# A hybrid decoder step: the first running sequence enters the mixer's projection at half slot 26 in place of 29, the attention norm moves into its last half slots, and output tile 0 precedes the first scores

## The chip, the cores and the metric

The kernel runs on one core of one Trainium2 chip. The metric is device time in microseconds (us) of one execution. The engines are PE (TensorE; PEld is its weight load), DVE (VectorE), ACT (ScalarE), POOL (GpSimd) and SP (SyncE, whose queue issues most DMAs). They run their own instruction streams and meet at semaphores.

## The reference, cut to what matters

One layer is a macaron block over 256 prompt tokens and 8 running sequences of 8 new tokens each (320 tokens together, width 2048):

```python
x += 0.5 * SwiGLU(RMSNorm(x))
x += Mixer(RMSNorm(x))
x += 0.5 * SwiGLU(RMSNorm(x))
```

The mixer projects its input once, and splits the result into two head groups:

```python
q, gates, rows, hq, hk, hv, log_f, og = project(xn, w_in)
o_att = nsa_core(...)        # compressed, selected and window branches, gated
o_hg, s_T = hgrn2_chunked(hq, hk, hv, log_f, s0)   # chunks of 64 tokens
a = rms_norm(o_att, attn_gain)
h = rms_norm(o_hg, hg_gain) * silu(og)
y = concatenate([a, h]) @ w_out
```

Prompt and running sequences share the weights. A running sequence also attends to 1024 cached tokens: its compressed scores give the blocks to select, the softmax of each branch is weighted by a gate, and the values are summed over all three branches. The attention norm needs the attention output of all sequences (a sum over 1024 channels of each token).

## The kernel before, in words

All matmuls on weights are fp32 products made of three fast ones: a weight tile is split into a high part `whi` (ACT, a copy) and a low part `wlo` (DVE, a subtraction), the activations likewise, and PE sums `whi*xh + whi*xl + wlo*xh`. There are two buffers of `whi` and `wlo`.

The stages in time are: the compressed branch of the cached tokens, the first SwiGLU (`FFN1`), the mixer's input projection (`pe_in`, `act_in`, `dve_in`, `sync_in`), the mixer's end with the output projection (the rest of `mix_pe`, `mix_act`, `mix_dve`, `mix_pool`, `mix_sync`), and the second SwiGLU.

**The input projection** is 53 weight tiles, a = 0 to 52. PE works each tile in two halves of 8 k-tiles (24 matmuls of 320 columns a half, L746 to L748). Tile a and half give the half slot `half_slot(a, half) = 2*(a - 21) + half` (L851), so an even half slot is a tile's half 0 and an odd one its half 1. All the attention work is written by hand into these half slots: before each half, PE issues `pe_att`, `pe_sample` and `pe_values_turned` of the half slot, and ACT and DVE have loops with the same half slots. On DVE each iteration begins with the eviction of the last tile (`in_evict`, L759) and the low part of the next one (`in_lo`, L731), which waits for ACT's high part (`in_hi`, L726), which waits for the last tile's end; then come the half slots' own pieces:

```python
                if a:
                    in_evict(dve, a - 1)
                if a + 1 < N_IN:
                    in_lo(dve, a + 1)
...
                for half in range(2):
...
                    dve_att(dve, link, half_slot(a, half))
                    dve_sample(dve, link, half_slot(a, half))
```

*Prompt attention* has eight units n = 0 to 7 (two blocks of 128 queries, four groups; odd n has 256 keys, even n 128). Unit n starts at half slot `START[n]` (L1133) and takes a step a half slot: steps 0 and 1 scores (PE L1161 to L1163, DVE adds the bias L1250 and takes the maxima), step 2 + i the exponentials on ACT (i is 0 for even n, 1 for odd), the next step the probabilities on DVE (`dve_att_probs`, L1271 to L1281), then PE transposes them (L1177, L1180; it waits for `a_p`, L1170), and at step 6 + 2i the values (L1195).

*The running sequences* start at half slot `S0` (L1303) and take four half slots each, overlapped by one sequence: `sample_piece(hs) = divmod(hs - S0, 4)` gives sequence `it` and piece. Piece 0: PE's first scores of `it` (L1325, L1313); DVE's compressed maximum (L1476 to L1479), `scaled(it - 1)`, the weighting of the last sequence's probabilities (L1522 to L1533, ends with `s_p`), and the shares of `it` (L1484 to L1486). Piece 1: PE transposes the weighted rows of `it - 1` (`turn`, L1349; its first waits for `s_p`) and sums the shares over groups; DVE takes the window's maximum. Piece 2: two more transposes, the importance of the blocks, the selection (L1503 to L1517). Piece 3: PE's values of `it - 1` (L1366, 52 matmuls), DVE's copies of the output (`outputs`, L1552). SP reloads keys after `s_sc` of the sequence before and values after `s_pv`, in the same loop as the weight tiles (`sync_in`).

The HGRN2 gates follow from half slot `GATES` = 60: transposes of its values (L1655), sigmoids and logarithms on ACT, running sums on DVE (L1639, `h_cum`).

**The mixer's end.** ACT squares the attention output in two buffers and PE sums the squares (`act_att_squares` L1685, `pe_att_sums` L1693), ACT takes the root, DVE the reciprocal and eight scalings (`dve_att_scale`, L1701), ACT copies them into `xh` (L1706) and POOL forms `xl` (L1710). The HGRN2 chunks and the output projection's 32 half tiles then run in 20 beats: on an even beat the scores of a chunk (`pe_hgrn_scores`, L1757, transposes L1764), on an odd one its results (L1777 to L1784), from beat 10 a head of the running sequences each (`pe_head`, L1902, L1911), from beat 12 the sum of a head's squares (L1949). `OUT_AT` says which beat has which output tile (`pe_out`, L1742 to L1744; weights `ohi` L1719 and `olo` L1723, eviction `dve_out_evict` L1731). The decays of a chunk are subtractions on DVE (`dve_decays`, L1825 to L1829), exponentials on ACT (L1792 to L1801) and products on DVE (`dve_decayed`, L1843 to L1848); the scores wait for these.

Of the kernel before, what the change touches and what calls it, by code (L numbers as in the profile page):

```python
# [20 lines left out]
P = 128  # L21
D = 2048
KT = D // P
TP, NB, TS = 256, 8, 8
T = TP + NB * TS
# [10 lines left out]
HG = 8  # L36
# [50 lines left out]
def build(nc, io, scr):  # L87
    ctx = ExitStack()
    with ctx:
# [142 lines left out]
        ks_ = at("ks", 66.125, [P, 2, HG, 64])  # L232
        osq = at("osq", 70.125, [P, 2, T])
        ort = at("ort", 72.625, [P, T])
        vt = at("vt", 92.125, [P, 3, HG * P])
# [613 lines left out]
        def pe_in(pe):  # L849
            pe.sem_inc(s["s_pv"], 1)  # L850
            pe.sem_inc(s["s_sc"], 1)  # L851
            for a in range(N_IN):
                if a == 1:
                    pe_norm(pe, 1)
                if a == 3:
                    pe.wait_ge(s["g_sig"], 2)
                    for i in range(2):
                        tr = pe.transpose(bank[7][:, i * 48:(i + 1) * 48], gsig[:, i * P:(i + 1) * P], ident[0:48, 0:48])
                    tr.then_inc(s["g_tr"], 1)
                if a in SUM_AT:  # L860
                    pe_sums(pe, SUM_AT[a])
                if a in ROW_AT:
                    pe_rows(pe, ROW_AT[a])
                if 8 <= a < 10:
                    pe_compress(pe, 0, a - 8)
                if a == 10:
                    pe.wait_ge(s["nrt"], 2)
                    pe_compress_second(pe, 8, 0, hcp, w2p, 16)
                if 10 <= a < 12:
                    pe_compress(pe, 1, a - 10)  # L870
                if a == 11:
                    pe_compress_norm(pe, 4, 16, kq_p)
                if a == 13:
                    pe.wait_ge(s["c_rs"], 5)
                    pe_compress_second(pe, 9, 1, hcp, w2p, 16)
                for half in range(2):
                    pe_att(pe, half_slot(a, half))
                    pe_sample(pe, half_slot(a, half))
                    pe_values_turned(pe, half_slot(a, half))
                    in_matmuls(pe, a, half)  # L880
            pe_sample(pe, half_slot(N_IN, 0))

        def act_in(act):
            for a in range(N_IN):
# [30 lines left out]
                for half in range(2):  # L915
                    act_att(act, half_slot(a, half))
                    act_sample(act, half_slot(a, half))
                    for idx in turned_values(half_slot(a, half))[0:1]:
                        act_values_turned(act, idx)
                    act_gates(act, half_slot(a, half))  # L920

        def act_bound(act):
# [15 lines left out]
        def dve_in(dve, link):  # L938
            dve.sem_inc(s["s_add"], 1)
            dve.sem_inc(s["s_o"], 1)  # L940
            for a in range(N_IN + 1):
# [21 lines left out]
                for half in range(2):  # L963
                    for idx in turned_values(half_slot(a, half))[1:2]:
                        dve_values_turned(dve, idx)
                    if half_slot(a, half) == GATES + 4:
                        dve_gates(dve, link, GATES + 4)
                    dve_att(dve, link, half_slot(a, half))
                    dve_sample(dve, link, half_slot(a, half))
                    if half_slot(a, half) < GATES + 4:  # L970
                        dve_gates(dve, link, half_slot(a, half))

        def pool_in(pool):
# [43 lines left out]
        def sync_in(sp):  # L1017
            for a in range(N_IN):
# [11 lines left out]
                if a == 19:  # L1030
# [6 lines left out]
                    sync_bias(sp, 1)  # L1037
                if a in (26, 30):
                    k = (a - 26) // 4
                    sp.wait_ge(s["a_add"], 8 * k + 8)  # L1040
                    sync_bias(sp, 2 + k)
                if a == 27:
                    sync_sample_bias(sp)
                if a == 33:
                    sp.wait_ge(s["a_add"], 24)
                    sync_window_keys(sp, 0)
                if a == 37:
                    sp.wait_ge(s["a_tr"], grp0[7])
                    sync_keys(sp, 0)
                if a >= 39 and a % 2:  # L1050
                    b = (a - 37) // 2
                    sp.wait_ge(s["s_sc"], b + 1)
                    sync_window_keys(sp, b)
                    sync_keys(sp, b)
                if a >= 40 and a % 2 == 0:
                    sync_values(sp, (a - 40) // 2)
            sync_values(sp, NB - 1)

# [22 lines left out]

        OUT_AT = {**{b: b for b in range(11)}, 12: 11, 14: 12, 17: 13, 18: 14, 19: 15}
        BEAT_OF = {i: b for b, i in OUT_AT.items()}
# [12 lines left out]
        def mix_sync(sp):  # L1096
# [10 lines left out]
            for b in range(BEATS):  # L1107
# [7 lines left out]
                if b in OUT_AT and OUT_AT[b] + 5 < N_OUT:  # L1115
                    i = OUT_AT[b]
                    if i == 0:
                        out_load(sp, 4)
                    out_load(sp, i + 5)
            for i in range(21, N_OUT):  # L1120
# [5 lines left out]
        UNITS = [(i, g) for g in range(G) for i in range(2)]  # L1126
        START = [8 * (n // 2) + 3 * (n % 2) - 2 for n in range(8)]
        grp0 = [0]
# [173 lines left out]

        S0 = 29  # L1303

# [163 lines left out]
        def dve_sample(dve, link, hs):  # L1468
# [85 lines left out]

            if hs == S0 - 9:
                dve.wait_ge(s["bb_ld"], 16 * 3 * HEADS)
# [49 lines left out]

        GATES = 60

# [71 lines left out]

        def act_att_squares(act):
            for x in range(8):
                if x >= 2:
                    act.wait_ge(s["o_ss"], x - 1)
                act.activation(osq[:, x % 2, :], mixed(x), ACT.Square).then_inc(s["o_sq"], 1)  # L1685
# [151 lines left out]
        def dve_decayed(dve, link, c):  # L1837

            for k in range(parts(c)):
# [4 lines left out]
                dve.tensor_tensor(d, d, hk[:, :, CH * c:CH * c + d.shape[2]], ALU.mult).then_inc(s["h_mul2"], 1)  # L1844
            dve.wait_ge(s["h_exp2"], 2 * c + 1)
            dve.tensor_tensor(ks_[:, c % 2], ks_[:, c % 2], hk[:, :, chunk(c)], ALU.mult).then_inc(s["h_ks"], 1)
# [121 lines left out]
        def mix_pe(pe):  # L1968
            pe_in(pe)
            pe.wait_ge(s["ev"], EV_IN)  # L1970
            pe.wait_ge(s["s_o"], 4 * NB + 1)
            pe_att_sums(pe)
            pe.wait_ge(s["hv_eva"], 3)
            pe.wait_ge(s["hv_evd"], 3)
            for b in range(BEATS):
                if b < 2 * (NC + 1):
# [13 lines left out]
        def mix_act(act):  # L1990
            act_in(act)
            act_out(act, 0)
            act.wait_ge(s["s_o"], 4 * NB + 1)
            act_att_squares(act)
            act.wait_ge(s["h_cum"], HG)
            act_decays(act, 0)
            act_carried(act, 0)
            for x in range(8):
                act_mixed_hi(act, x)
            for b in range(BEATS + 1):  # L2000
                if b in OUT_AT:
# [28 lines left out]
        def mix_dve(dve):  # L2030
            link = Chain(dve, s["dve_chain"])
            dve_in(dve, link)
            link(dve.memset(am[:, :, :], 0.0))
            dve_out(dve, 0)
            dve.wait_ge(s["h_cum"], HG)
            dve_decays(dve, 0)
            dve_att_scale(dve)
            dve_decayed(dve, link, 0)
            for b in range(BEATS):
                if b < 2 * NC:  # L2040
# [4 lines left out]
                if b in OUT_AT:  # L2045
                    i = OUT_AT[b]
                    if i:
                        dve_out_evict(dve, i - 1)
                    dve_out(dve, i + 1)
# [266 lines left out]
```

## Time and profile before

| what | us |
|---|---|
| median of 3 runs | 2978.03 (2975.53 to 2979.44) |
| profiled execution, its own time | 2977.91 |
| its span, first to last instruction | 2976.1 |
| mixer's input projection with half slots | about 1190 to 1762 |
| handover and beats | about 1762 to 1980 |

| engine | busy, share of span |
|---|---|
| PE | 2914.7 us, 98% |
| DVE | 1478.0 us, 50% |
| ACT | 969.4 us, 33% |
| POOL | 130.5 us, 4% |

The mean granted TensorE clock is 0.976 of 2.4 GHz. How to read it: times in rows are from the start of the span. A timeline row is the start, the duration, engine, line, operation, and what it writes and reads; a bracket at its end is the idle time of the engine before it and what ended that. Matmuls are pipelined, so successive ones start closer together (0.147 us for 320 columns) than one lasts (0.31 us). A row of stretches gives the length, the busy time of each engine with its instructions, the granted clock (1.00 is 2.4 GHz, 0.50 is 1.2 GHz), the DMA share and GB/s.

### The profile page before, as it was taken

What the parts mean: (1) busy time and instruction counts of PE and PEld (TensorE: products, weight loads), DVE (VectorE), ACT (ScalarE), POOL (GpSimd) and SP (SyncE); (2) the same over time, 40 slices, a digit from 0 to 9 for tenths busy, and PEclk for the clock granted to TensorE, in tenths of its full rate; (3) what the DMA queues carried; (4) which work ended last, traced back from release to release, by engine and by line L of the source; (5) the groups of instructions that cost most, each with busy time, mean ns of one, the idle gap of its engine ahead of it and who ended that gap; (6) DMA issues with size and microseconds to landing.
All of it is one profiled execution on the core that took longest, in us unless ns stands there. A gap on an engine that the chain in (4) does not pass through costs nothing.

```text
span 2976.1 us, 46764 instructions
## 1 busy us (share of the span) xinstructions
PE 2914.7 (98%) x18952; PEld 2760.0 (93%) x18952; DVE 1478.0 (50%) x1828; ACT 969.4 (33%) x1097; POOL 130.5 (4%) x193
## 2 busy tenths in 40 slices
PE   8999999999999999999999989999999999999999
PEld 5788999999999999998888878789999999999999
DVE  4424444434444444456566667575444434444433
ACT  3423232222232334334332253234333223222222
POOL 2110000000000000110000000120000000000000
PEclk9999999999999999999999997789999999999999
DMA  8364555455455454542336651335545455455454
GB/s 214 100 196 121 147 155 155 127 151 173 142 155 145 127 166 142 199 159 101 104 119 212 213 170 55 112 114 163 154 142 151 125 146 172 146 150 154 116 149 139
DMA packets 637320, 437.45 MB, mean 147 GB/s; under 512 B 20109, under 2 KB 621901, under 8 KB 629661
## 3 DMA queue, kind: packets, MB, share of 16 engines
q1 hardware_dynamic: 634210, 419.13, 47.0%
q0 software_dynamic: 2608, 13.71, 1.5%
q10 hardware_dynamic: 380, 2.93, 0.3%
q8 instruction: 83, 1.36, 0.2%
q14 instruction: 39, 0.32, 0.0%
HBM read 422.33 MB, written 21.65 MB: 149 GB/s over the span
## 4 chain that ended last, share of the span: by engine, by line
PE 95%; DVE 3%; ACT 1%; issue 1%; DMA 0%; POOL 0%; ACTq 0%; DVEq 0%
PE bank L410 21%; PE bank L411 21%; PE bank L412 21%; PE bank L746 4%; PE bank L748 4%; PE bank L747 4%; PE bank L671 2%; PE bank L673 2%; PE bank L672 2%; PE bank L1366 2%; PE bank L1742 1%; PE bank L1743 1%; PE bank L1744 1%; PE bank L1195 1%; PE bank L1911 1%; PE bank L2197 1%
## 5 line engine op out<-in xcount | busy, mean ns | idle before, releaser
L410 PE MATMUL bank<-xh,whi 128*128 128x320 f32 x2816 | 871.7, 310 | 1.4 <-DVE wlo L324 1.4
L411 PE MATMUL bank<-xl,whi 128*128 128x320 f32 x2816 | 871.1, 309 | 0.0
L412 PE MATMUL bank<-xh,wlo 128*128 128x320 f32 x2816 | 871.1, 309 | 0.0
L324 DVE TENSOR_TENSOR wlo<-wraw,whi 128x2048 fp32r<-128x2048 f32 (+1 forms) x305 | 612.5, 2008 | 487.4 <-ACT whi L320 485.7
L320 ACT ACTIVATE whi<-wraw 128x2048 fp32r<-128x2048 f32 (+1 forms) x305 | 513.1, 1682 | 718.5 <-PE bank L412 718.5
L410 PEld LDWEIGHTS bank<-xh,whi 128*128 128x128 f32 x2816 | 529.7, 188 | 2.0 <-issue 1.9
L411 PEld LDWEIGHTS bank<-xl,whi 128*128 128x128 f32 x2816 | 529.7, 188 | 0.0
L412 PEld LDWEIGHTS bank<-xh,wlo 128*128 128x128 f32 x2816 | 529.5, 188 | 0.0
L410 PE MATMUL bank<-hh,whi 128*128 128x320 f32 x1408 | 436.8, 310 | 9.1 <-DVE hl L378 9.1
L411 PE MATMUL bank<-hl,whi 128*128 128x320 f32 x1408 | 436.4, 310 | 0.0
L412 PE MATMUL bank<-hh,wlo 128*128 128x320 f32 x1408 | 436.3, 310 | 0.0
L410 PEld LDWEIGHTS bank<-hh,whi 128*128 128x128 f32 x1408 | 265.5, 189 | 10.2 <-DVE hl L378 10.2
L746 PE MATMUL bank<-xh,whi 128*128 128x320 f32 (+1 forms) x848 | 272.4, 321 | 2.4 <-DVE wlo L731 1.3
L412 PEld LDWEIGHTS bank<-hh,wlo 128*128 128x128 f32 x1408 | 265.5, 189 | 0.0
L411 PEld LDWEIGHTS bank<-hl,whi 128*128 128x128 f32 x1408 | 265.5, 189 | 0.0
L748 PE MATMUL bank<-xh,wlo 128*128 128x320 f32 (+1 forms) x848 | 263.7, 311 | 0.0
L747 PE MATMUL bank<-xl,whi 128*128 128x320 f32 (+1 forms) x848 | 263.6, 311 | 0.0
L340 ACT ACTIVATE sg<-tg 128x320 f32<-128x320 f32 x88 | 41.6, 472 | 450.0 <-DVE tg L362 449.9
L746 PEld LDWEIGHTS bank<-xh,whi 128*128 128x128 f32 (+1 forms) x848 | 160.0, 189 | 27.1 <-issue 24.1
L726 ACT ACTIVATE whi<-wraw 128x2048 fp32r<-128x2048 f32 x52 | 99.4, 1912 | 251.5 <-PE bank L748 245.0
L362 DVE TENSOR_TENSOR tg<-bank,rs 128x320 f32<-128x320 f32 x88 | 43.3, 492 | 242.6 <-PE bank L412 242.6
L747 PEld LDWEIGHTS bank<-xl,whi 128*128 128x128 f32 (+1 forms) x848 | 160.1, 189 | 0.7
(338 smaller groups left out, 3036.0 us busy)
## 6 DMA issues: line engine op xcount, KB each, us to landing
wraw<-in_w_ffn_gate_up SPq DMA_DIRECT2D x176, 1024.0 KB, 5.4
wraw<-in_w_ffn_down SPq DMA_DIRECT2D x128, 704.0 KB, 4.5
wraw<-in_w_mix SPq DMA_DIRECT2D x52, 1024.0 KB, 5.0
pages<-in_cache_cmp SPq DMA_DIRECT2D x128, 128.0 KB, 2.1
oraw<-in_w_mix_out SPq DMA_DIRECT2D x32, 512.0 KB, 3.3
k_sel<-in_slc_k SPq DMA_DIRECT2D x64, 128.0 KB, 2.0
s_v<-in_slc_v SPq DMA_DIRECT2D x64, 128.0 KB
o_win_sample<-in_state_win_kv POOLq DMA_DIRECT2D x8, 1008.0 KB, 15.6
```

The lines of the kernel that those rows point to most:

```text
L320: act.activation(whi[:, a % 2, 0:size], wraw[:, a % RAW, 0:size], ACT.Copy).then_inc(s["hi_ready"], 1)
L324: dve.tensor_tensor(wlo[:, a % 2, 0:size], wraw[:, a % RAW, 0:size], whi[:, a % 2, 0:size].bitcast(F32), ALU.subtract).then_inc(s["lo_read ...
L410: pe.matmul(b, whi[:, a % 2, c], h[:, kk, :], start=first, stop=False)
L411: pe.matmul(b, whi[:, a % 2, c], lo_[:, kk, :], start=False, stop=False)
L412: mm = pe.matmul(b, wlo[:, a % 2, c], h[:, kk, :], start=False, stop=end)
L671: pe.matmul(bank[b0 + et][:, :], w1h[:, j, r, e], hi, start=(j, r) == (0, 0), stop=False)
L672: pe.matmul(bank[b0 + et][:, :], w1h[:, j, r, e], lo, start=False, stop=False)
L673: mm = pe.matmul(bank[b0 + et][:, :], w1l[:, j, r, e], hi, start=False, stop=(j, r) == (7, 1))
L726: act.activation(whi[:, g % 2, 0:size], wraw[:, a % 2, 0:size], ACT.Copy).then_inc(s["hi_ready"], 1)
L746: pe.matmul(o, whi[:, g % 2, c], xh[:, k, :], start=k == 0, stop=False)
L747: pe.matmul(o, whi[:, g % 2, c], xl[:, k, :], start=False, stop=False)
L748: mm = pe.matmul(o, wlo[:, g % 2, c], xh[:, k, :], start=False, stop=k == KT - 1)
```

## The change

`S0` goes from 29 to 26, `GATES` from 60 to 57, and `START` from (-2, 1, 6, 9, 14, 17, 22, 25) to (-2, 1, 5, 8, 12, 15, 19, 22). SP's loads for the bias tables, keys and values move by two tiles. The squares of the attention output and chunk 0's carried decays go to ACT's half slot 62, the sums to PE's half slot 63 (before the last dense half), the scaling to DVE's. After the projection PE begins with output tile 0; each beat's tile has a number one higher than before, up to beat 10, and tile 12 comes at beat 13. `osq` and `ort` lie at other addresses.

```diff
-        osq = at("osq", 70.125, [P, 2, T])
-        ort = at("ort", 72.625, [P, T])
+        osq = at("osq", 104.125, [P, 2, T])
+        ort = at("ort", 106.625, [P, T])
...
                     pe_values_turned(pe, half_slot(a, half))
+                    if half_slot(a, half) == GATES + 6:
+                        pe_att_sums(pe)
                     in_matmuls(pe, a, half)
...
                     act_gates(act, half_slot(a, half))
+                    if half_slot(a, half) == GATES + 5:
+                        act_att_squares(act)
+                        act.wait_ge(s["h_cum"], HG)
+                        act_carried(act, 0)
...
                     if half_slot(a, half) < GATES + 4:
                         dve_gates(dve, link, half_slot(a, half))
+                    if half_slot(a, half) == GATES + 6:
+                        link(dve.memset(am[:, :, :], 0.0))
+                        dve_att_scale(dve)
...
-                if a in (26, 30):
-                    k = (a - 26) // 4
+                if a in (24, 28):
+                    k = (a - 24) // 4
...
-                if a == 37:
+                if a == 35:
                     sp.wait_ge(s["a_tr"], grp0[7])
                     sync_keys(sp, 0)
-                if a >= 39 and a % 2:
-                    b = (a - 37) // 2
+                if 37 <= a < 51 and a % 2:
+                    b = (a - 35) // 2
...
-                if a >= 40 and a % 2 == 0:
-                    sync_values(sp, (a - 40) // 2)
-            sync_values(sp, NB - 1)
+                if a >= 38 and a % 2 == 0:
+                    sync_values(sp, (a - 38) // 2)
...
-        OUT_AT = {**{b: b for b in range(11)}, 12: 11, 14: 12, 17: 13, 18: 14, 19: 15}
+        OUT_AT = {**{b: b + 1 for b in range(11)}, 13: 12, 17: 13, 18: 14, 19: 15}
...
-        START = [8 * (n // 2) + 3 * (n % 2) - 2 for n in range(8)]
+        START = [7 * (n // 2) + 3 * (n % 2) - 2 for n in range(8)]
...
-        S0 = 29
+        S0 = 26
...
-            if hs == S0 - 9:
+            if hs == S0 - 6:
...
-        GATES = 60
+        GATES = S0 + 31
...
         def act_att_squares(act):
+            act.wait_ge(s["s_o"], 4 * NB + 1)
...
-            pe.wait_ge(s["s_o"], 4 * NB + 1)
-            pe_att_sums(pe)
             pe.wait_ge(s["hv_eva"], 3)
             pe.wait_ge(s["hv_evd"], 3)
+            pe_out(pe, 0)
             for b in range(BEATS):
...
             act_out(act, 0)
-            act.wait_ge(s["s_o"], 4 * NB + 1)
-            act_att_squares(act)
-            act.wait_ge(s["h_cum"], HG)
-            act_decays(act, 0)
-            act_carried(act, 0)
             for x in range(8):
                 act_mixed_hi(act, x)
+            act_decays(act, 0)
+            act_out(act, 1)
...
-            link(dve.memset(am[:, :, :], 0.0))
             dve_out(dve, 0)
             dve.wait_ge(s["h_cum"], HG)
             dve_decays(dve, 0)
-            dve_att_scale(dve)
             dve_decayed(dve, link, 0)
+            dve_out(dve, 1)
...
-                    if i:
-                        dve_out_evict(dve, i - 1)
+                    dve_out_evict(dve, i - 1)
```

## Rows read from the trace of the kernel before

**Rows 1.** Stretches: length, busy time of PE, PEld, DVE, ACT, POOL, clock, DMA.

```profile
1610.00:1660.00 50.00, 49.86 (x349) 43.48 (x349) 31.92 (x79) 13.39 (x20) 1.60 (x8) 1.00 0.67 212
...
1762.00:1800.00 38.00, 24.89 (x178) 20.73 (x176) 31.44 (x62) 20.94 (x47) 7.69 (x8) 0.73 0.51 181
```

**Rows 2.** Waits of PE: us in total, times, longest.

```profile
PE bank L1757 <- DVE dk L1844: 11.6, 3, 9.5
PE bank L410 <- DVE hl L378: 9.1, 4, 2.4
```

**Rows 3.** Timeline of PE over two tiles of the running-sequence part.

```profile
1597.08 1.03 PE L1349 MATMUL bank<-ident,ss 128*128 128x128 f32 x8
...
1618.16 0.36 PE L1325 MATMUL bank<-knb,qb 128*64 128x80 f32 x4
...
1619.31 0.42 PE L746 MATMUL bank<-xh,whi 128*128 128x320 f32 x1
...
1622.93 1.03 PE L1349 MATMUL bank<-ident,ss 128*128 128x128 f32 x8
```

**Rows 4.** Timeline of DVE over the same two tiles.

```profile
1599.28 2.29 DVE L731 TENSOR_TENSOR wlo<-wraw,whi 128x2048 fp32r<-128x2048 f32 x1 [1.51 <-ACT whi L726]
...
1601.49 0.68 DVE L1492 TENSOR_TENSOR ss<-bank,bb 128x512 f32<-128x512 f32 x1
...
1618.56 0.17 DVE L1476 TENSOR_TENSOR ss<-bank,bb 128x8 f32<-128x8 f32 x1 [3.25 <-PE bank L1325]
...
1621.03 0.75 DVE L1533 TENSOR_SCALAR ss<-ss,st_s 128x1024 f32<-128x1024 f32 x1
```

**Rows 5.** Timelines of DVE and PE: probabilities of one unit, scores of the next.

```profile
1392.02 0.22 DVE L1271 TENSOR_REDUCE stat<-scc 128x4 f32<-128x64 f32 x1 [1.21 <-ACT scc L1237]
...
1395.47 0.23 DVE L1281 TENSOR_TENSOR scc<-scc,stat 128x64 f32<-128x64 f32 x1
...
1396.79 0.49 PE L1161 MATMUL bank<-kk,q 64*128 64x128 f32 x2
...
1398.23 0.42 PE L746 MATMUL bank<-xh,whi 128*128 128x320 f32 x1
```

**Rows 6.** A gap in PE's timeline, and stretches after three gaps.

```profile
1371.66 1.09 PE L1177 MATMUL bank<-ident,sc 128*128 128x128 f32 x8 [3.36 <-ACT mrt L785]
...
1371.60:1381.60 10.00, 9.94 (x43) 8.99 (x44) 8.02 (x11) 1.99 (x4) 1.00 (x5) 0.66 0.27 105
551.00:557.00 6.00, 5.20 (x35) 5.20 (x36) 2.09 (x2) 0.07 (x1) 0.00 (x0) 1.00 0.35 102
2347.90:2354.90 7.00, 6.97 (x37) 6.98 (x38) 1.54 (x1) 0.30 (x1) 0.00 (x0) 0.76 0.36 103
```

**Rows 7.** Timeline of SP's queue: the value pages of one sequence.

```profile
1616.64 7.98 SPq L1461 DMA_DIRECT2D s_v<-in_slc_v  x8
```

**Rows 8.** Timeline of PE at the handover.

```profile
1762.02 2.79 PE L1366 MATMUL bank<-pts,s_v 128*128 128x64 f32 x24
...
1769.23 6.61 PE L1693 MATMUL bank<-osq,ones 128*128 128x320 f32 x16 [1.30 <-ACT osq L1685]
...
1798.70 2.00 PE L1777 MATMUL bank<-am,vt 64*128 64x64 f32 x16
```

**Rows 9.** Timelines of DVE and POOL at the handover.

```profile
1779.05 4.39 DVE L1701 SCALAR_TENSOR_TENSOR q<-q,gain_att,ors 128x320 f32<-128x320 f32 x8
...
1785.10 0.95 DVE L1843 TENSOR_TENSOR dq<-dq,proj 128x128 f32<-128x128 f32 x1
...
1796.95 0.27 DVE L1843 TENSOR_TENSOR dq<-dq,proj 128x128 f32<-128x128 f32 x1
...
1782.07 7.69 POOL L1710 TENSOR_TENSOR xl<-q,xh 128x320 fp32r<-128x320 f32 x8 [46.98 <-ACT xh L1706]
```

**Rows 10.** Timeline of PE: the small matmuls of two HGRN2 heads.

```profile
1915.50 1.95 PE L1902 MATMUL bank<-qi,s 128*128 128x8 f32 x16
...
1921.49 3.58 PE L1902 MATMUL bank<-qi,s 128*128 128x8 f32 x16
```

More of the change, by code:

```diff
@@ L1116, in mix_sync @@
                     i = OUT_AT[b]
-                    if i == 0:
+                    if b == 0:
                         out_load(sp, 4)
+                        out_load(sp, 5)
                     out_load(sp, i + 5)
@@ L1844, in dve_decayed @@
                 dve.tensor_tensor(d, d, hk[:, :, CH * c:CH * c + d.shape[2]], ALU.mult).then_inc(s["h_mul2"], 1)
-            dve.wait_ge(s["h_exp2"], 2 * c + 1)
+            dve.wait_ge(s["h_exp2"], 2 * c + 1 if c else 2)
             dve.tensor_tensor(ks_[:, c % 2], ks_[:, c % 2], hk[:, :, chunk(c)], ALU.mult).then_inc(s["h_ks"], 1)
```

## The prediction, made before the changed kernel was built

> **What bounds the kernel now.** I read the page first: TensorE (PE) is busy for nearly the whole span, the other engines for half of it at most. An average hides stages, so I then read the stretches of the mixer's input projection, where the change lies. In the middle of the running-sequence part PE is busy for 49.86 of 50 us, while VectorE (DVE) works for 31.92 us [rows 1]. PE bounds there, with no slack: whatever makes it wait is paid in full. The waits say what it waited for: nothing in the running-sequence part; the largest is 11.6 us at the first HGRN2 scores, 9.5 us of it in one piece, where input projection hands over to output projection [rows 2]. That handover is what the change can shorten. The projection before it is what it can spoil.
>
> **Parity, which decides this case.** A half slot is eight k-tiles of one weight tile. The code starts every tile (even half slot, half 0) with two things on DVE, in program order ahead of attention or sequence work: eviction of the last tile and `in_lo` of the next. `in_lo` waits for ScalarE's (ACT) `in_hi`, which waits for the last tile to end. So in an even half slot DVE is not free for other work until 4.41 us after PE entered the tile: PE enters at 1597.08, the first sequence operation follows `in_lo` at 1601.49 [rows 3, 4]. In an odd half slot DVE is free at once.
> Before, S0 = 29, so pieces 0 and 2 of each sequence fall in odd half slots. After, S0 = 26: they fall in even ones. Piece 0 of sequence it holds `scaled(it-1)`, and PE's first operation of piece 1, one half slot later, transposes its result. The START table shifts too: units 2, 3, 6 and 7 change parity (6, 9, 22, 25 become 5, 8, 19, 22).
>
> **Sequence stalls.** PE passes piece 0 in 4.77 us: first scores from 1618.16, dense half from 1619.31, piece 1 at 1622.93 [rows 3]. DVE needs 3.22 us from its first addition (1618.56) to the end of the last scaling (1621.03 + 0.75) [rows 4]. Before, it ends at 1621.78, 1.15 us ahead of PE. After, it starts at 4.41 and ends at 7.63, while PE is there at 4.77: a stall of 2.9 us. I go through the pieces: 0 (it = 0) has no scaled; at it = 1 PE also does unit 7's values in that half slot and comes late enough; it = 2 to 8 stall, seven times, **20.3 us**. The last has no first scores but value transposes ahead; I give it the same. Pieces 1 and 3 become easier, piece 2's results are wanted one half slot and 5.7 us of values later: no further stall.
> **Attention stalls.** A unit's probabilities take DVE 3.68 us (1392.02 to 1395.70) and all were in odd half slots; PE transposes them in the next. For units 3 and 7 they now fall in half slots 12 and 26, ending at 4.41 + 3.68 = 8.09. At 12 PE has only a unit of scores ahead (1.44 us) and the dense half (3.62), together 5.06 [rows 5, 3]: 3.0 us. At 26 it has the sequence's first scores, 4.77: 3.3 us. Units 2 and 6 also flip, but the values of the unit before stand ahead of their transposes and cover them. Sum **6.3 us**. Nine stalls, 26.6 us, which move no work away.
>
> **The clock after a stall.** The nearest rows are gaps of PE in dense work. The gap of 3.4 us before 1371.66 was followed by 10 us at a mean of 0.66, part at 1.2 GHz and part at 2.4 [rows 6]: 3.4 us lost. Of four gaps of 2.1 to 2.4 us at the change from gate to down projection (9.1 us in all [rows 2]), the one at 551 was followed by 6 us at 1.00, the one at 2348 by 7 us at 0.76, 1.7 us lost [rows 6]; the other two divide alike. So a gap of 3 us costs 0 to 3.4 us more. I take 1.1 (1.7 in two of three, nearest to the shorter gaps, since the engine is dense around it): **10 us**, bounds 0 and 31.
>
> **The queues.** SP's loads move by four half slots, sequences by three, so SP waits for PE's release rather than the reverse. Eight value pages take it 7.98 us [rows 7], eight key pages much the same; with the waits some 21 of 26 us a sequence. A load waits behind them for at most a few us, and weight tiles are wanted more than ten later. Cost nothing; if that cover were gone, some 5 us a sequence. The load of `xt` and two output tiles come earlier, which harms nothing. POOL's query copies wait on the same semaphore as before and keep their lead. Gates and scans move by three half slots into the last two tiles; ACT has room.
>
> **The handover.** Before: the last dense half ends at 1762.02, then values (5.8 us), squares and sums (1769.23, 6.61 us), a wait of 9.5, scores, output tile 0, results at 1798.70 [rows 8]: 36.7 us. Its mean granted clock was 0.73 [rows 1]. After, values (5.75) and sums lie before the last dense half, at full clock. Each sum still goes back and forth with ACT's squares, two buffers: I take 6.2 us, the first two squares being ready. Call the end of the last half T. Scales end 7.6 us after the sums (1775.84 to 1783.44) [rows 8, 9], of which 3.6 are covered. While POOL forms `xl` (7.69 us), DVE's products slow from 0.27 to 0.95 us [rows 9], so the last four scales, the eviction and `olo` of tile 0 end at about T + 8.5 instead of T + 5.7 (4.0 for the scales, 0.5, 1.2). Scores of tile 0 wait for that: PE stands still for 8 us again. Tile 0 runs to T + 13.5, partly at 1.2 GHz; decays, exponentials and products follow on DVE until T + 16, scores until T + 16.6, output tile 1 until T + 20; DVE's next decays, an eviction now in front, `olo` and masks (7 us) free the results at T + 22.7. Less tile 1, taken from a later beat (3.5 us): 5.75 + 6.2 + 22.7 - 3.5 = 31.2, **5.5 us saved**, bounds 3 and 9.
> The page GPSIMD Engine Reference of the Trainium skill (Specifications) says that POOL's port is contended only by DVE instructions with two SBUF inputs or in a two-port mode. By it the scales, with two such inputs, slow as I took them, while the eviction from PSUM does not; if nothing slowed, the saving would be about 3 us larger.
> **Beats.** Two output tiles among the HGRN2 heads (beats 12 and 14) become one (beat 13). Heads after a dense tile run at full clock: 16 small matmuls take 1.95 us against 3.58 [rows 10]. One warm head fewer costs 0 to 4 us; I take **1.5**.
>
> **Sum.** 20.3 + 6.3 + 10 - 5.5 + 1.5 = +32.6 us. The profiled execution took 2977.9 us, span 2976.1 plus 1.8 around it, and the median of three is 2978.0, so no correction: 3010.5, given as **3010 us** (+1.1%).
>
> **Rivals.**
> *A, faster.* The stalls don't come because PE reaches piece 1 later than I hold, or DVE has its scaled row done: then only the handover counts. For: PE was busy for only 24.89 of 38 us about the handover [rows 1], and the saving could reach 9. Against: order on DVE is fixed and 4.41 us stands in every tile read. The deciding point is scaling's end before PE's 4.77 us. Time 2977.9 - 5.5 + 1.5 = 2974, best 2969. Chance 0.10, and 0.05 for stalls so short that they cancel it (2972 to 2984).
> *B, the clock falls after every stall*, as it did after the 3.4 us gap: 9 x 3.4 = 31 in place of 10, 3031 us. For: our gaps are nearer to 3.4 than to 2.4. Against: that stretch also held small matmuls. Chance 0.20. The page TensorE: Matmul & The Clock Gate of the Trainium skill (Loop structure matters more than you think) says that a long wait between matmuls drops the clock and that VectorE work beside them does not; its rule is this rival's.
> *C, the clock never falls*: 26.6 - 5.5 + 1.5, 3000 us, with the best handover 2997. For: two of four gaps. Chance 0.20. My forecast itself 0.45.
> A form of "it does not do what it says": the half tile before the first scores is no cover, since it waits for the same scales; that is in my sum.
>
> **Numbers.** A measurement here tells apart about 0.2%, 6 us. The range runs from 2988, which takes in C and partly hidden stalls, to 3034, B with the later heads. Faster by over 0.2%: 0.09; within: 0.06; slower: 0.85.
>
> **What would show it.** Right: in the profile after, PE waits on `ss` (L1533's product) before the transposes of piece 1, about 2.9 us seven times, and on `sc` twice; DVE's scaling directly behind `wlo`; a cycle of two tiles at 28.8 us or more instead of 25.85 (1597.08 to 1622.93); granted clock below 1 in the sequence part; some 8 us of standing before output tile 0; results at T + 23. Wrong: a sequence part with PE busy throughout, or handover under 15 us. I would be most wrong if DVE's share of an even half slot is less late than 4.41 us.

## The result, and the profile after

Four runs of the changed kernel took 3013.91 to 3018.09 us, median **3016.56 us**; four of the kernel before, beside them, 2975.53 to 2979.44, median 2977.94. The ratio is 1.0126 (95% interval 1.0114 to 1.0138): 38.6 us slower. The prediction was 3010 us in a range of 2988 to 3034. The profiled execution took 3016.03 us with a span of 3014.2, at a mean granted clock of 0.971.

The waits of PE from 1380 to 2040 us of the kernel after (us in total, times, longest) show where it stood. In the kernel before this list was led by 11.6 us on `dk` [rows 2].

```profile
PE bank L1358 <- DVE ss L1542: 19.3, 7, 3.3
PE bank L1752 <- DVE olo L1733: 8.3, 3, 7.4
PE bank L1186 <- DVE scc L1290: 5.9, 2, 3.1
PE bank L1787 <- DVE am L1870: 1.5, 1, 1.5
PE bank L1189 <- DVE pt L1230: 0.7, 1, 0.7
PE bank L1752 <- POOL xl L1720: 0.6, 1, 0.6
PE bank L1204 <- issue: 0.6, 1, 0.6
PE bank L1375 <- issue: 0.6, 1, 0.6
```

The nine waits of the forecast are there: seven on `ss`, the scaled rows of a sequence, and two on `scc`, the probabilities of units 3 and 7. Four of them in PE's timeline (the two of attention, and one in the middle and the last of the sequences'):

```profile
1444.85 1.49 PE L1186 MATMUL bank<-ident,sc 128*128 128x128 f32 x6 [2.82 <-DVE scc L1290]
...
1541.64 1.75 PE L1186 MATMUL bank<-ident,sc 128*128 128x128 f32 x7 [3.11 <-DVE scc L1290]
...
1628.59 0.66 PE L1358 MATMUL bank<-ident,ss 128*128 128x128 f32 x4 [2.67 <-DVE ss L1542]
...
1778.21 0.98 PE L1358 MATMUL bank<-ident,ss 128*128 128x128 f32 x7 [3.26 <-DVE ss L1542]
```

What DVE did before the third, beside [rows 4]. PE had begun this tile's scores at 1620.99. DVE's low part of the next weight tile ends at 1625.39, the first sequence operation starts behind it, and the last scaling ends at 1628.53:

```profile
1623.10 2.29 DVE L731 TENSOR_TENSOR wlo<-wraw,whi 128x2048 fp32r<-128x2048 f32 x1 [1.51 <-ACT whi L726]
1625.31 0.16 DVE L1485 TENSOR_TENSOR ss<-bank,bb 128x8 f32<-128x8 f32 x1
...
1627.78 0.75 DVE L1542 TENSOR_SCALAR ss<-ss,st_s 128x1024 f32<-128x1024 f32 x1
```

The reader should see three things here: 4.32 us from PE's entry to DVE's first operation (4.41 forecast), 7.54 to the end of the scaling (7.63 forecast), and PE ready at 4.93 (1628.59 less 2.67; 4.77 forecast). The stretches behind the nine waits, in order (length, busy times of PE, PEld, DVE, ACT, POOL, granted clock, DMA share, GB/s):

```profile
1444.80:1454.80 10.00, 9.95 (x40) 9.59 (x41) 4.17 (x10) 0.60 (x1) 0.00 (x0) 0.51 0.05 21
1541.60:1551.60 10.00, 9.96 (x50) 7.82 (x52) 3.64 (x11) 3.05 (x6) 0.00 (x0) 0.71 0.05 18
1598.40:1605.40 7.00, 6.91 (x35) 5.30 (x36) 2.79 (x8) 1.42 (x3) 0.00 (x0) 0.76 0.72 255
1628.50:1635.50 7.00, 6.91 (x35) 4.97 (x36) 2.67 (x8) 1.42 (x3) 0.00 (x0) 0.76 0.79 256
1658.60:1665.60 7.00, 6.97 (x35) 5.20 (x36) 2.61 (x7) 1.42 (x3) 0.00 (x0) 0.76 0.71 243
1688.60:1695.60 7.00, 6.91 (x47) 5.71 (x49) 3.16 (x9) 2.20 (x4) 0.00 (x0) 1.00 0.75 251
1717.10:1724.10 7.00, 6.94 (x35) 5.07 (x36) 2.63 (x8) 1.42 (x3) 0.00 (x0) 0.76 0.78 261
1747.20:1754.20 7.00, 6.99 (x35) 5.35 (x36) 2.60 (x7) 1.42 (x3) 0.00 (x0) 0.76 0.74 255
1778.20:1785.20 7.00, 6.99 (x41) 6.84 (x42) 4.01 (x3) 5.52 (x8) 0.00 (x0) 0.76 0.41 157
```

The clock stood at 1.2 GHz for a while behind eight of nine waits. At 0.76 over 7 us a stretch loses 1.7 us; at 0.51 over 10 us, 4.9.

The handover, to be read beside [rows 8, 9]: PE's first output tile and its first results, the start of VectorE's work, and POOL beside it.

```profile
1819.11 0.61 PE L1752 MATMUL bank<-xh,ohi 128*128 128x320 f32 x1 [7.42 <-DVE olo L1733]
...
1835.32 2.00 PE L1787 MATMUL bank<-am,vt 64*128 64x64 f32 x16 [1.54 <-DVE am L1870]
```

```profile
1811.44 5.61 DVE L1711 SCALAR_TENSOR_TENSOR q<-q,gain_att,ors 128x320 f32<-128x320 f32 x8
1816.98 0.48 DVE L759 TENSOR_TENSOR proj<-bank,rs 128x320 f32<-128x320 f32 x1
1817.38 1.48 DVE L1733 TENSOR_TENSOR olo<-oraw,ohi 128x1024 fp32r<-128x1024 f32 x1
```

```profile
1813.29 8.91 POOL L1720 TENSOR_TENSOR xl<-q,xh 128x320 fp32r<-128x320 f32 x8 [55.95 <-ACT xh L1716]
```

Call T the end of the last dense half: T = 1819.11 - 7.42 = 1811.69, and the results start at T + 23.6. The last of the 32 output half tiles, 16 of which come behind the beats, can be read from the last start in these two answers on the line of the output tiles, of the kernel before and of the one after:

```profile
L1742 PE MATMUL bank<-xh,ohi x256: 302/309/935, 1794.1 to 2027.9; 128*128 128x320 f32 x128
```

```profile
L1752 PE MATMUL bank<-xh,ohi x256: 305/310/936, 1819.1 to 2066.3; 128*128 128x320 f32 x128
```

**A ledger of the 38 us.** Up to T the kernel after is 49.7 us later (1811.69 against 1762.02). Of this, 11.05 is work that only moved ahead of T: values 5.75, sums 5.3. The waits above that lie ahead of T sum to 27.1 (19.3 + 5.9 + 0.7 + 0.6 + 0.6). Four waits of the kernel before are gone, 4.3 us, which the prediction had not seen (they come up below), and one of 0.3: 4.6. The rest, 49.7 - 11.05 - 27.1 + 4.6 = **16.1 us, I put down to the slower clock behind the waits**. (It is a remainder: 0.3 of it lies ahead of the first prompt transposes, which start at 1371.97 against 1371.66. The kernel before lost 1.6 behind one of its own waits, shown below, so the loss in the kernel after would be 17.7; the nine stretches above add up to 17.9.) The handover takes 11.05 + 23.6 - 3.5 (output tile 1, taken from a later beat) = 31.2 us against 36.7: 5.5 saved. From the results to the last output tile: before 229.2, after 231.0 with one tile of 3.5 us fewer, so the beats, with the half tiles behind them, cost 5.3. Sum: 27.1 - 4.6 + 16.1 - 5.5 + 5.3 = 38.4, and behind the last output tile 0.3 comes back; the spans differ by 38.1.

### The profile page after: what moved, and what is told of

Read it like the earlier page. It is cut to its first block, busy times and chain, and to the rows that moved or that the text cites. A ratio compares the mean times of both kernels' runs of the same rounds, so it can differ in the third digit from the quotient of the medians.

```text
span 3014.2 us, 46763 instructions
## 1 busy us (share of the span) xinstructions
PE 2935.9 (97%) x18952; PEld 2772.5 (92%) x18952; DVE 1477.1 (49%) x1828; ACT 971.6 (32%) x1097; POOL 145.2 (5%) x193
## 4 chain that ended last, share of the span: by engine, by line
PE 94%; DVE 4%; ACT 1%; issue 1%; DMA 0%; ACTq 0%; DVEq 0%
PE bank L410 21%; PE bank L411 21%; PE bank L412 21%; PE bank L746 4%; PE bank L747 4%; PE bank L748 4%; PE bank L671 2%; PE bank L673 2%; PE bank L672 2%; PE bank L1375 2%; PE bank L1752 1%; PE bank L1753 1%; PE bank L1754 1%; PE bank L1204 1%; PE bank L1921 1%; ACT whi L726 1%
## 5 line engine op out<-in xcount | busy, mean ns | idle before, releaser
L748 PEld LDWEIGHTS bank<-xh,wlo 128*128 128x128 f32 (+1 forms) x848 | 161.8, 191 | 0.4
## 6 DMA issues: line engine op xcount, KB each, us to landing
o_win_sample<-in_state_win_kv POOLq DMA_DIRECT2D x8, 1008.0 KB, 15.9
```

The costliest lines, as they stand in the source:

```text
L748: mm = pe.matmul(o, wlo[:, g % 2, c], xh[:, k, :], start=False, stop=k == KT - 1)
```

## The experiments

Ten kernels ran, each in rounds with the kernel before beside it.

| run | median, us | ratio to before, 95% interval |
|---|---|---|
| after | 3016.56 | 1.0126 (1.0114 to 1.0138) |
| e1_order_after | 2975.56 | 0.9993 (0.9983 to 1.0003) |
| e2_order_before | 2973.59 | 0.9983 (0.9973 to 0.9992) |
| e3_order_seq_only | 2986.74 | 1.0032 (1.0017 to 1.0046) |
| e4_fill | 3000.14 | 1.0078 (1.0061 to 1.0095) |
| e5_act_first | 2964.66 | 0.9953 (0.9936 to 0.9970) |
| e6_pool_late | 2966.51 | 0.9957 (0.9941 to 0.9974) |
| e7_heads_before | 2966.49 | 0.9961 (0.9947 to 0.9975) |
| e8_heads_12_14 | 2966.57 | 0.9960 (0.9946 to 0.9974) |
| e9_fill_handover | 2964.74 | 0.9962 (0.9948 to 0.9975) |
| e10_fill_heads | 2969.25 | 0.9966 (0.9952 to 0.9979) |

### Is it the order of work on VectorE?

The residue is the low part of the next weight tile (`in_lo`). The first two runs form it behind the attention and sequence work of a tile's first half, on the kernel after and on the one before (`A_H` is 21, the tile of half slot 0):

```diff
-                if a + 1 < N_IN:
+                late = a >= A_H
+                if a + 1 < N_IN and not late:
                     in_lo(dve, a + 1)
...
                     dve_sample(dve, link, half_slot(a, half))
+                    if a + 1 < N_IN and late and half == 0:
+                        in_lo(dve, a + 1)
```

In the third run `late` holds only from a = 35, so the sequences get the new order and the prompt attention keeps the old one.

> The kernel after, with one edit on VectorE: from tile 21 of the input projection on, the residue of the next tile (in_lo) is formed behind the attention and sequence work of the half slot instead of ahead of it. My theory (VectorE is not free for that work until the residue is done, and TensorE reaches the result first): all nine stalls on the sequence's scaled row and on the probabilities (about 25 us) and the clock lost behind them (about 12 us) vanish; what the change saves at the handover is then about eaten by the HGRN2 heads: 2975 to 2984 us against 3016.6. Rival (the stalls come from the pieces' own length, or from a queue): stays at 3010 to 3017, with the waits in the same places.

> The control: the kernel before with the same edit of the order on VectorE. There TensorE never waited in the sequence part, so the edit should do nothing: 2975 to 2981 us. Rival (the order is a gain or a loss of its own, for instance because the residue comes late for the next tile): over 6 us away, and then the first run has to be read against this one.

> The kernel after, with the late residue only from tile 35 on (half slot 28). The seven sequence stalls vanish, the two on attention probabilities (half slots 12 to 13 and 26 to 27) stay. My theory: 6 to 7 us of waits and 6 to 8 us of clock stay behind them, so 12 to 15 us above the run with the late residue throughout, about 2992. Rival (a stall costs only its own length): 6 us above it, about 2985.

Measured: 2975.6, 2973.6 and 2986.7 us. With the late residue on the kernel after, all nine waits are gone and the time is 41.0 us shorter. This settles the cause of the waits: nothing but VectorE's order was changed. By the traces, 34.9 us of it lie ahead of T (1776.8 against 1811.7). The handover is the same; the beats take 3.2 us less (227.8 against 231.0) and the second SwiGLU 2.3 less (945.6 against 947.9), and no run shows that these two come of the order. The third run keeps the two attention waits and the one on `pt`:

```profile
PE bank L1189 <- DVE scc L1293: 5.9, 2, 3.1
...
PE bank L1192 <- DVE pt L1233: 0.7, 1, 0.7
```

It is 11.2 us above the first, 6.6 of it waits: these cost 1.7 times their length. That is nearer to my theory (12 to 15) than to the rival (6). The runs of the first kernel spread over 10 us, so I read it by stage too: from the first prompt transposes to T the first run takes 403.5 us and the third 414.3, 10.8 more.

The control did not come out at zero, as I expected. It is 5.1 us faster than the kernel before by the medians (2978.7 in its rounds), 4.5 by the spans, and the reason stands in the waits of the kernel before, in a row that I had passed over because it names no engine:

```profile
PE bank L1195 <- issue: 4.3, 4, 1.1
```

```profile
1413.07 3.62 PE L1195 MATMUL bank<-pt,vp 128*64 128x512 f32 x8 [1.07 <-issue]
```

Ahead of the values of the odd units PE stood still four times for 1.07 us (one of them shown); in the control the row is gone, and a wait of 0.9 us on `scc` has come. Of the four stretches of 10 us behind them in the kernel before, three have a clock of 1.00; the other is

```profile
1461.70:1471.70 10.00, 10.00 (x34) 6.36 (x35) 4.28 (x10) 0.17 (x2) 0.00 (x0) 0.84 0.29 105
```

The releaser has no name in the waits, but VectorE's timeline shows it. In the even half slot ahead (half slot 8 for unit 1), the copy of the last transposed probabilities stands behind the residue; it ends at 1412.96, and the values follow at 1413.07, at the start of the odd half slot:

```profile
1410.08 2.29 DVE L731 TENSOR_TENSOR wlo<-wraw,whi 128x2048 fp32r<-128x2048 f32 x1 [1.52 <-ACT whi L726]
1412.29 0.67 DVE L1221 COPY pt<-bank 16x512 f32<-16x512 f32 x1
```

The edit of the order alone removes all four. So the order of work on VectorE already cost the kernel before 4.3 us, and the change cures this (one wait of 0.6, ahead of unit 7's values, is left) while it makes nine longer ones. By the code, units 3 and 7 change parity, and ahead of the values of units 1 and 5 PE now has another unit's scores in that half slot. The gain of the control is larger than the spans say: from the first prompt transposes (1371.66 before, 1373.94 in the control) to the end of the last dense half (1762.02, 1757.01) it is 7.3 us. Waits and the clock behind one of them explain 5.3; the other 2 stay open.

### What the clock costs behind a wait

```diff
                 for half in range(2):
+                    if half_slot(a, half) in FILL:
+                        pe.wait_ge(s["ev"], evicted(a - 1))
+                        for k in range(18):
+                            mm = pe.matmul(bank[(a + 1) % 2][:, 0:T], whi[:, (IN0 + a) % 2, 0:P], xh[:, k % KT, :],
+                                           start=True, stop=True)
```

`FILL` is the half slots 13, 27 and 27 + 4 * it for it = 2 to 8.

> The kernel after, with 18 dense matmuls (128x128 by 128x256 or so, results overwritten by the tile that follows) put ahead of TensorE's pieces in each of the nine half slots in which it stalls. They stand in the time that TensorE waits, about 2 us of 2.7, so the time of the wait is unchanged and only the idleness goes. My theory (the clock falls behind eight of the nine stalls, about 12 us in all): the granted clock of the sequence part goes to 1.00 and the time falls to about 3004. Rival (the clock behind the stalls costs nothing, since TensorE waits for VectorE anyway, or the fillers cost their own length): 3013 to 3020.

Measured: 3000.1 us, 16.4 below the kernel after. The stretch of 240 us that holds eight of the nine waits, in the kernel after and in this run:

```profile
1540.00:1780.00 240.00, 218.50 (x1435) 185.01 (x1436) 135.51 (x322) 66.82 (x87) 19.70 (x31) 0.95 0.53 174
```

```profile
1540.00:1780.00 240.00, 238.02 (x1656) 210.10 (x1656) 144.32 (x327) 74.36 (x95) 19.73 (x31) 1.00 0.54 174
```

PE waits for the same row of VectorE, but busy, and the granted clock stays at 1.00. The first output tile starts 15.2 us sooner (1803.9 against 1819.1). The ledger gave 16.1 for the clock by subtraction, this run gives 15 to 16 by itself (T is 15.9 sooner): nine waits, 25 us idle, cost some 16 more, 1.8 us each on average. I had expected 12 here, and 10 in the prediction.

### A short wait with a long tail

The first run had a wait of its own, on ACT:

```profile
1748.62 4.54 PE L1378 MATMUL bank<-pts,s_v 128*128 128x64 f32 x24 [1.55 <-ACT pts L1411]
```

ACT's copy of the last sequence's probabilities stands behind the logarithms of the gates and the high part of the next weight tile; the old order hid it behind the wait on `ss`. The edit, on ACT alone:

```diff
-                if a + 1 < N_IN:
+                first = half_slot(a, 0) == S0 + 34
+                if a + 1 < N_IN and not first:
                     in_hi(act, a + 1)
...
                     act_sample(act, half_slot(a, half))
+                    if first and half == 0:
+                        in_hi(act, a + 1)
```

> The first run (late residue) showed a wait of its own: at 1748.62 TensorE waits 1.55 us for ScalarE's copy of turned probabilities, which stands behind the high part of the next weight tile, and is granted 0.50 for the 12 us that follow (1750 to 1762). Edit: in that one tile ScalarE takes the copy first. My theory (a short wait at this place costs its own 1.6 us and some 5 us of clock behind it): the wait goes, 2968 to 2971 us against 2975.6. Rival (the slow clock there belongs to the small matmuls of the values and comes without a wait too): 2973 to 2975.

Measured: **2964.66 us**, 10.9 below the first run, seven times the length of the wait and more than I expected. The stretches behind the wait in the first run, and the same work in this one:

```profile
1748.60:1754.60 6.00, 5.99 (x32) 5.99 (x33) 4.69 (x5) 2.14 (x4) 0.00 (x0) 0.58 0.00 0
1754.60:1760.60 6.00, 6.00 (x28) 6.00 (x28) 0.58 (x4) 0.79 (x2) 0.00 (x0) 0.50 0.00 0
1760.60:1766.60 6.00, 6.00 (x34) 6.00 (x34) 0.98 (x2) 0.04 (x1) 0.00 (x0) 0.78 0.99 375
```

```profile
1746.40:1752.40 6.00, 6.00 (x56) 6.00 (x55) 5.12 (x6) 3.86 (x5) 0.00 (x0) 1.00 0.00 0
1752.40:1758.40 6.00, 6.00 (x42) 6.00 (x42) 2.33 (x8) 0.83 (x2) 0.00 (x0) 1.00 0.62 218
```

Behind this wait come 52 matmuls of 64 columns, and the clock was at 1.2 GHz through them and well into the dense half behind, some 13 us; they lose 2.5 + 3.0 + 1.3 = 6.8 us, and T is 8.7 us sooner without the wait (1768.1 against 1776.8). Behind a wait of 2.67 us with a dense half tile next the loss was 1.7. The profiled spans differ by 8.9 (2973.8 and 2964.9), and this explains 8.4 of it (1.55 and 6.8); the medians differ by 2 more, and the first run's times spread over 10 us. By stage the effect holds: from the first prompt transposes to T this kernel and the five below, whose code is the same there, take 393.6 to 395.9 us, against 403.5 in the first run.

This kernel beats the one before by 13.8 us, and the control by 8.9.

### The handover and the beats

All on the last kernel. The first holds POOL back until VectorE's eight scales are done:

```diff
             pool.wait_ge(s["x_hi"], x + 1)
+            if x == 0:
+                pool.wait_ge(s["o_ap"], 8)
```

> The run with ScalarE's copy first, and GpSimd forms the low parts of the normed attention output only once all eight scales of VectorE are done, so the two don't run beside each other. My prediction's term (VectorE's products slow beside GpSimd, which costs 3 us of the handover): the scales keep one length, VectorE's residue of output tile 0 is done 1 to 3 us earlier, and the time falls by 1 to 3 us, unless the low parts are then what tile 0 waits for. Rival (no contention between the two, or the low parts become the bound): 0 to 3 us slower.

VectorE without this edit (e5_act_first), and then with it:

```profile
1767.89 6.24 DVE L1717 SCALAR_TENSOR_TENSOR q<-q,gain_att,ors 128x320 f32<-128x320 f32 x8
...
1775.86 0.94 DVE L1841 TENSOR_TENSOR dq<-proj 128x128 f32<-128x128 f32 x1
...
1779.49 0.28 DVE L1841 TENSOR_TENSOR dq<-proj 128x128 f32<-128x128 f32 x1
```

```profile
1768.42 3.79 DVE L1717 SCALAR_TENSOR_TENSOR q<-q,gain_att,ors 128x320 f32<-128x320 f32 x8
...
1777.85 0.95 DVE L1843 TENSOR_TENSOR dq<-proj 128x128 f32<-128x128 f32 x1
...
1779.86 0.95 DVE L1843 TENSOR_TENSOR dq<-proj 128x128 f32<-128x128 f32 x1
```

The contention is real: alone, the eight scales take 3.79 us instead of 6.24. But POOL's work has to lie somewhere, and now it slows seven of the decays' subtractions instead of three, each by 0.67 us. The low part of output tile 0 is done 2.2 us sooner after the reciprocal's start, the first results come 1.0 us later (27.0 us after it against 26.0), and the time is the same: 2966.5. The row on the eviction from PSUM (0.48 us, with POOL busy or not) goes with what the Trainium skill says in GPSIMD Engine Reference (Specifications), that VectorE contends when it has two SBUF inputs.

The next two move output tiles among the beats:

```diff
-        OUT_AT = {**{b: b + 1 for b in range(11)}, 13: 12, 17: 13, 18: 14, 19: 15}
+        OUT_AT = {**{b: b + 1 for b in range(10)}, 12: 11, 14: 12, 17: 13, 18: 14, 19: 15}
```

and, for the other, `{**{b: b + 1 for b in range(11)}, 12: 12, 14: 13, 18: 14, 19: 15}`.

> The run with ScalarE's copy first, and output tiles at the same beats as in the kernel before among the HGRN2 heads (12 and 14, then 17 to 19); the tile that is now at the front is taken from beat 10. My theory (a head behind a dense tile runs at full clock, 1.95 us against 3.58, and the change gave up one of two such tiles): 2 to 4 us faster than with the tile at beat 13 alone. Rival (the tile missing at beat 10 costs as much there): same within 1 us.

> As the last, but the tile is taken from beat 17, so that every scores and results beat keeps its tile: tiles at beats 12 and 14, then 18 and 19. My theory: 2 to 4 us faster than with the tile at beat 13 alone. Rival (beats 15 to 17 are now three heads in a row without a dense tile, all at half clock, and TensorE waits for ScalarE's roots there): same or up to 2 us slower.

Both miss: 2966.5 and 2966.6 us, no faster than with one tile at beat 13. In e7_heads_before the tile at beat 12 does warm the head behind it (the fourth), but the second head, behind the beat that lost its tile, is cold instead. Here is the matmul row of these two heads, the second and the fourth, in e5_act_first and then in e7_heads_before:

```profile
1889.89 1.95 PE L1918 MATMUL bank<-qi,s 128*128 128x8 f32 x16
...
1902.55 3.58 PE L1918 MATMUL bank<-qi,s 128*128 128x8 f32 x16
```

```profile
1882.78 3.58 PE L1918 MATMUL bank<-qi,s 128*128 128x8 f32 x16
...
1904.41 1.95 PE L1918 MATMUL bank<-qi,s 128*128 128x8 f32 x16
```

In the trace of e8_heads_12_14 five of eight heads are at full clock instead of four, yet results to last output tile take 229.4 us against 227.8. That trace is of the slowest of its five executions (2972.83 us), so why its warm heads bring nothing stays open.

The last two fill PE's standing before output tile 0, and the second has the beats of e7_heads_before as well:

```diff
             pe_in(pe)
+            pe.wait_ge(s["ev"], evicted(N_IN - 2))
+            for k in range(12):
+                pe.matmul(bank[1][:, 0:T], ones[:, :], osq[:, k % 2, :], start=True, stop=True)
             pe.wait_ge(s["ev"], EV_IN)
```

> The run with ScalarE's copy first, and 12 matmuls of ones by 128x320 (about 0.6 us each, results overwritten) on TensorE in the 8.1 us for which it stands before output tile 0. The wait stays as long, only the idleness goes. My theory (the standing costs its length, and then half clock: in the kernel after, output tile 0 takes 5.9 us where a dense half tile takes 3.6): tile 0 and the scores behind it run at full clock, 2 to 3 us faster than 2964.7. Rival (the clock there is paid back, since VectorE's decays set the results at T + 23.6 anyway): same within 1 us.

> The last run's kernel with output tiles at beats 12 and 14 and none at 10, as a candidate for the fastest. The runs on the beats so far showed no difference, so I expect the time of the last run within 1.5 us; over 2 us faster would say that the heads' clock depends on how TensorE comes into them.

Measured: 2964.7 and 2969.3 us. The rival holds: from T to the results e9_fill_handover takes 24.1 us, e5_act_first 23.6. In the timeline of e9_fill_handover, tile 0 now runs at full clock from 1773.27, and PE then waits for the decays:

```profile
1773.27 0.38 PE L1758 MATMUL bank<-xh,ohi 128*128 128x320 f32 x1 [0.98 <-DVE olo L1739]
...
1779.35 4.80 PE L1773 MATMUL bank<-dq,dk 128*16 128x16 f32 x64 [2.18 <-DVE dk L1860]
```

A new gap of 2.18 us puts the scores (4.80 us, 2.83 at full clock in e1_order_after) back at 1.2 GHz. VectorE's chain of reciprocal, scales and decays sets the end of the handover. The last run was no faster, and its runs (2965.33 to 2972.33) and those of the run before it (2963.67 to 2972.86) are too wide to tell them apart.

## Why the prediction was right, and where its terms were off

The direction, the mechanism and the likeliest case were right; 3010 was 6.6 us short of 3016.56. By its steps:

- **Parity and the nine waits.** Right in number, place and releaser. The seven of the sequences were forecast at 20.3 us and took 19.3, the two of attention at 6.3 and took 5.9. Moving the residue behind the pieces (first run) removes all nine. Rival A, that they don't come, is out.
- **Waits of the kernel before that vanish.** Missed: 4.6 us, four waits of 1.07 among them. The step that failed was the reading of "what it waited for": I took the waits with an engine's name and left out the one with none. Three small waits that I had not counted came, 0.7 and twice 0.6.
- **The clock behind a wait**: forecast 10 us with bounds of 0 and 31, measured 16.1 by the ledger and 15 to 16 by the run with fillers. This is the largest mis-sized term. I counted a fall in two of three; it was eight of nine, and 4.9 and 2.9 us behind the two attention waits. Rival B had the frequency nearly right and the price, 3.4 us each, too high; rival C is out. The Trainium skill, TensorE: Matmul & The Clock Gate (Loop structure matters more than you think), says that PE goes cold where it waits long between matmuls. Eight of nine waits agree; the ninth, and three of the four waits of 1.07 us in the kernel before, were followed by a clock of 1.00.
- **The handover**: 5.5 us saved, forecast 5.5. That the two agree so closely is luck: the results came at T + 23.6 where I had 22.7, and the sums took 5.3 where I had 6.2, and the two errors cancel. The 8 us of standing (7.4) is no cost of its own, though: filled, it changes nothing, since the decays set the results. That POOL slows VectorE was right. The estimate that 3 us would come back without it was not tested: no run takes POOL's work away, and put later it only slows other operations.
- **The beats**: forecast 1.5, bounds 0 and 4, measured 5.3. In the other kernels with the same beats and the same handover the same sum gives 2.0 to 2.1 (e1_order_after: 1800.4 to 2028.2, plus 3.5, against 229.2), and 3.3 in e4_fill. So the forecast about holds for the tile given up, and some 3 us more belong to how PE's clock stood in this kernel: three heads full at 2.4 GHz where e1_order_after has four. Why it differs between two kernels with the same instructions there stays open.
- **The queues.** Nothing in the waits of any run names a load in this part: cost nothing, as forecast.

The terms' errors sum to clock +6.1, beats +3.8, waits that vanish -4.6, and waits +0.5 (27.1 against 26.6): 5.8 of the 6.

So the change was sound but for its parity. With the order mended on VectorE, and in one tile on ACT (e5_act_first), it gains 8.9 us against the control by the medians (2964.7 and 2973.6), 6.7 by the profiled spans (2964.9 and 2971.6). Of these 6.7, 3.8 lie ahead of the start of the last output matmul (2019.5 against 2023.3): the handover's saving, less what the beats cost. The other 2.9 lie in the second SwiGLU (945.4 against 948.3 us), where both kernels do the same work. Kernels with the same edits ahead of it showed both figures there (945.4 in e5_act_first, 948.0 in e6_pool_late), so that part can't be laid to the change.

## What to carry to other kernels

Where work is laid into slots by hand, a shift by an odd number of slots changes what stands ahead of each piece on the other engines: list for both parities what each engine does first in the slot, and put long work that nobody needs soon (here the residue of a weight tile wanted two half slots later) behind the short work that PE awaits. Price a wait in a PE-bound stage at its length and some more for the clock (here 16 us for 25 us of waits), and most where small matmuls follow. Read the waits without a named releaser too, and when a wait is removed, look at which one it covered.

## What the runs showed of the hardware

- Behind three of four waits of 1.07 us the clock stayed at 1.00. Waits of 2.7 to 3.3 us lost 1.7 us of clock in six of seven places in the sequence part, and 2.9 and 4.9 in the attention part. A wait of 1.55 us with small matmuls behind it was followed by some 13 us at 1.2 GHz and lost 6.8. The length of a wait alone doesn't set its price.
- Idleness can be paid for with useless work: 18 overwritten matmuls in each of nine waits gave 16.4 us back, though within its half slot VectorE's row came no sooner.
- VectorE's operations on two tiles in SBUF took nearly the same time more beside POOL's, whatever their size: the decays' subtractions 0.67 us each (0.95 against 0.28 for 128x128, 1.22 against 0.55 for 128x384), the four scales that ran beside POOL 0.6 each. It was less for the largest, the low part of an output tile (1.48 and 1.77 against 1.22 for 128x1024). In proportion small ones suffer most.
